# An encoder layer's key stage: first key weights and first key tile loaded in halves

## The diff under test

Key weights and key tile 0 are each loaded as two halves of four channel blocks, in the order first half of the weights, first half of the tile, second half of the weights, second half of the tile, ahead of tile 1. Two semaphores are new. VectorE scales the first four blocks when the first half of the weights is there, TensorE multiplies them when the first half of the tile is, and ScalarE squares tile 0 when both of its halves are.

```diff
--- before.py
+++ after.py
@@ -188,6 +188,7 @@
 
 
         c_loaded, xq_loaded, ck_loaded, kw_loaded = sem("c_loaded"), sem("xq_loaded"), sem("ck_loaded"), sem("kw_loaded")
+        ck2_loaded, x0_loaded = sem("ck2_loaded"), sem("x0_loaded")
         xk_loaded = [sem(f"xk_loaded{i}") for i in range(NX)]
         w_loaded = [sem(f"w_loaded{i}") for i in range(NRAW)]
         invc_loaded, on_loaded, y_stored = sem("invc_loaded"), sem("on_loaded"), sem("y_stored")
@@ -386,15 +387,19 @@
         @block.sync
         def _(sp):
             sp.dma_start(gm[:], a["g_mix"]).then_inc(ck_loaded, 16)
+            first, second = slice(0, KT // 2), slice(KT // 2, KT)
+            sp.dma_start(wckR[:, first], a["w_ck"][:, first]).then_inc(ck_loaded, 16)
+            sp.dma_start(key_tokens(0)[:, first], a["x_keys"][0][:, first]).then_inc(x0_loaded, 16)
+            sp.dma_start(wckR[:, second], a["w_ck"][:, second]).then_inc(ck2_loaded, 16)
+            sp.dma_start(key_tokens(0)[:, second], a["x_keys"][0][:, second]).then_inc(xk_loaded[0], 16)
 
             for t in range(NT):
                 if t >= NX:
                     last = t - NX
                     sp.wait_ge(xsq_done, last + 1)
                     sp.wait_ge(k_done, last + 1)
-                sp.dma_start(key_tokens(t), a["x_keys"][t]).then_inc(xk_loaded[t % NX], 16)
-                if t == 0:
-                    sp.dma_start(wckR[:], a["w_ck"]).then_inc(ck_loaded, 16)
+                if t:
+                    sp.dma_start(key_tokens(t), a["x_keys"][t]).then_inc(xk_loaded[t % NX], 16)
                 if t == 1:
                     sp.dma_start(wkwR[:], a["w_kw"]).then_inc(kw_loaded, 16)
                 if t == 3:
@@ -537,9 +542,11 @@
                     pe.wait_ge(cf_done, t - 4)
                     pe.wait_ge(kf_done, t - 4)
                     pe.wait_ge(csq_done, t - 4)
-                pe.wait_ge(xk_loaded[t % NX], 16 * (t // NX + 1))
+                if t:
+                    pe.wait_ge(xk_loaded[t % NX], 16 * (t // NX + 1))
                 for k in range(KT):
                     if t == 0 and k % 4 == 0:
+                        pe.wait_ge(xk_loaded[0] if k else x0_loaded, 16)
                         pe.wait_ge(wk_scaled, k // 4 + 1)
                     ins = T.matmul(key_bank(t), key_tokens(t)[:, k], wckR[:, k], start=(k == 0), stop=(k == KT - 1))
                 ins.then_inc(k_done, 1)
@@ -905,6 +912,8 @@
 
             def tokens_squared(t):
                 act.wait_ge(xk_loaded[t % NX], 16 * (t // NX + 1))
+                if t == 0:
+                    act.wait_ge(x0_loaded, 16)
                 if t >= NSQ:
                     act.wait_ge(ksum_done, t - NSQ + 1)
                 A.activation(key_squares(t), key_tokens(t), ACT.Square).then_inc(xsq_done, 1)
@@ -1226,6 +1235,8 @@
 
             dve.wait_ge(ck_loaded, 32)
             for k in range(KT):
+                if k == KT // 2:
+                    dve.wait_ge(ck2_loaded, 16)
                 ins = V.tensor_scalar(wckR[:, k], wckR[:, k], gm[:, k:k + 1], None, ALU.mult)
                 if k % 4 == 3:
                     ins.then_inc(wk_scaled, 1)
```

## The program it belongs to

```python
def reference(x, g_mix, w_in, g_kv, w_uk, w_uv, w_pool, pool_scale, w_o,
              g_ffn, w_up, conv_w, conv_b, w_down, g_final):
    h = rmsnorm(x, g_mix[l])
    proj = h @ w_in[l]
    q, c_raw, q_idx, k_idx, w_idx, u_pool = jnp.split(proj, SPLITS, axis=-1)
    c = rmsnorm(c_raw, g_kv[l])
    a_out = dsa_attention(q, c, q_idx, k_idx, w_idx, w_uk[l], w_uv[l])
    b_out = multiscale_pool(u_pool, w_pool[l], pool_scale[l])
    x = x + jnp.concatenate([a_out, b_out], axis=-1) @ w_o[l]
    x = x + conv_glu_ffn(rmsnorm(x, g_ffn[l]), w_up[l], conv_w[l], conv_b[l], w_down[l])
    return rmsnorm(x, g_final)
```

## Where the time went without the edit

| what | value |
|---|---|
| time, median of 3 runs (lowest, highest) | 670.47 us (669.98, 672.14) |
| the profiled execution: its own time; spans of its cores | 670.87 us; 667.1 to 668.7 us |
| busy: PE, DVE, ACT, POOL | 77%, 71%, 51%, 22% of the span |
| 0 to 10 us: PE busy; DMA engines' busy share, GB/s | 0.00 us; 0.66, 187 |
| 10 to 20 us: PE busy; DMA share, GB/s | 9.33 us; 1.00, 296 |
| 20 to 30 us: PE busy; DMA share, GB/s | 7.01 us; 0.94, 299 |
| issue of the key weights' load on SyncE's queue | 0.42 us |
| chain that ended last: PE, DVE, issue | 45%, 26%, 10% of the span |

### Its profile

One profiled execution on the slowest core, in us unless ns is written; L12 is line 12 of the kernel. 1 busy time (PEld: TensorE's weight loads), 2 busy tenths in 40 slices (PEclk: granted clock), 3 DMA queues, 4 the chain that ended last, 5 costly groups with the idle time before them and its releaser, 6 DMA issues.

```text
span 668.5 us, 9445 instructions; the slowest of 8 cores (667.1 to 668.7 us)
## 1 busy us (share of the span) xinstructions
PE 514.2 (77%) x3463; PEld 467.7 (70%) x3463; DVE 472.4 (71%) x942; ACT 340.8 (51%) x608; POOL 147.7 (22%) x94
## 2 busy tenths in 40 slices
PE   3798869825655334229999999886999999999992
PEld 3798766425554323117878888785999999999991
DVE  3799787999999999988763431227766666665674
ACT  3555465845443545415565664344555555555544
POOL 1101360002650212550000000350222222321311
PEclk9897898958887555559999999997999999999997
DMA  8970220040120000020000000152555555555612
GB/s 248 295 255 11 64 63 1 0 126 33 63 64 0 0 0 1 0 95 1 1 0 1 1 2 1 32 166 63 172 184 181 189 186 177 177 188 188 190 64 63
DMA packets 18845, 59.29 MB, mean 89 GB/s; under 512 B 2928, under 2 KB 4848, under 8 KB 18672
## 3 DMA queue, kind: packets, MB, share of 16 engines
q1 hardware_dynamic: 18800, 58.70, 28.2%
HBM read 57.65 MB, written 1.05 MB: 88 GB/s over the span
## 4 chain that ended last, share of the span: by engine, by line
PE 45%; DVE 26%; issue 10%; ACT 5%; DMA 1%; POOL 1%; DVEq 0%; ACTq 0%; POOLq 0%
PE ps L858 9%; PE ps L518 8%; PE ps L520 8%; PE ps L519 8%; DVE junk L1377 8%; PE ps L785 5%; PE ps L773 3%; DVE early_bias L1416 2%; DVE rank L1495 1%; DVE prob L1595 1%; ACT ps L997 1%; DVE drop L1402 1%; DVE scB L1368 1%; DMA wraw<-in_w_up 1%; PE ps L639 1%
## 5 line engine op out<-in xcount | busy, mean ns | idle before, releaser
L452 POOL TENSOR_TENSOR wL<-wraw,wH 128x1024 fp32r<-128x1024 f32 x42 | 104.8, 2500 | 362.7 <-ACT wH L894 357.9
L894 ACT ACTIVATE wH<-wraw 128x1024 fp32r<-128x1024 f32 x86 | 89.0, 1053 | 42.2 <-PE ps L520 25.0
L518 PE MATMUL ps<-h2H,wL 128*128 128x260 f32 x352 | 100.6, 286 | 6.7 <-DVE h2L L1654 6.5
L520 PE MATMUL ps<-h2H,wH 128*128 128x260 f32 x352 | 100.0, 284 | 0.0
L519 PE MATMUL ps<-h2L,wH 128*128 128x260 f32 x352 | 99.9, 284 | 0.0
L684 PE MATMUL ps<-cnt,G 128*128 128x1 f32 x68 | 17.5, 326 | 79.5 <-DVE junk L1377 79.5
L684 PEld LDWEIGHTS ps<-cnt,G 128*128 128x128 f32 x68 | 14.6, 267 | 88.3 <-DVE junk L1377 84.5
L518 PEld LDWEIGHTS ps<-h2H,wL 128*128 128x128 f32 x352 | 66.6, 189 | 7.6 <-issue 6.9
L519 PEld LDWEIGHTS ps<-h2L,wH 128*128 128x128 f32 x352 | 66.8, 190 | 0.0
L520 PEld LDWEIGHTS ps<-h2H,wH 128*128 128x128 f32 x352 | 66.8, 190 | 0.0
L544 PE MATMUL ps<-wckR,xraw 128*128 128x192 f32 x256 | 50.8, 359 | 17.0 <-DVE wckR L1229 10.2
(11 more groups left out here) (311 smaller groups left out, 1309.2 us busy)
## 6 DMA issues: line engine op xcount, KB each, us to landing
wraw<-in_w_up SPq DMA_DIRECT2D x44, 512.0 KB, 4.6
wraw<-in_w_down SPq DMA_DIRECT2D x22, 512.0 KB, 4.1
xraw<-in_x_keys SPq DMA_DIRECT2D x16, 512.0 KB, 9.0
wraw<-in_w_in SPq DMA_DIRECT2D x12, 512.0 KB, 4.6
wraw<-in_w_o SPq DMA_DIRECT2D x8, 512.0 KB, 4.0
xq<-in_xq SPq DMA_DIRECT2D x1, 1168.0 KB, 13.9
wckR<-in_w_ck SPq DMA_DIRECT2D x1, 768.0 KB, 7.4
invc<-in_inv_count SPq DMA_DIRECT2D x1, 520.0 KB, 6.1
```

The lines of the kernel that those rows point to most:

```text
L452: G_.tensor_tensor(part_lo(u), raw(u), f(part_hi(u)), ALU.subtract).then_inc(w_lo_pool, 1)
L518: T.matmul(out, aL, bH, start=start, stop=False)
L520: return T.matmul(out, aH, bH, start=False, stop=stop)
L894: A.activation(part_hi(u), raw(u), ACT.Copy).then_inc(w_hi, 1)
```

## On the chip

New time over old: 1.0036, so close to no change.

The kernel with the change took 673.84 us (median of 8 runs), the kernel before beside it 671.26 us: 1.0036 times, 95% interval 1.0021 to 1.0052. It is slower by about 2.4 us. The profiled execution took 674.49 us. The forecast was 670.7 us, range 669.0 to 672.1 us.

The account below looks back on a forecast made before the run. The prediction took VectorE, held by the landing of xq, to bound the key stage: 3 us won at the start, 3 us lost in waits, 0 to +0.5 us from loads, so 670.5 + 0.2 = 670.7 us, range 669.0 to 672.1 us.

Parts of the forecast that it names:

- TensorE and VectorE start some 3 us earlier: Kernel start: with 640 KB needed first instead of 1,280 KB, VectorE starts some 3 us earlier, and TensorE with it.
- The wait for tile 4 absorbs it: TensorE's 2.99 us wait until 27.41 us only grows with an earlier start; tile 4 lands up to 0.84 us later.
- VectorE, by the landing of xq, carries the stage: Key stage: own tokens xq land at 19.27 us as before; VectorE then runs from 22.40 to 29.69 us without pause.
- the sum of zero: Key stage: the 3 us won at the start are lost again in the waits at 22.40 and 27.41 us.
- The sum: 3 us won, 3 us lost, 0 to 0.5 us from the loads: Whole kernel: start gain lost in the waits at 22.40 and 27.41 us, loads add 0 to +0.5 us: 670.7 us.
- The strongest way to slower: Halved loads, limited by queue issues, land xq and tile 4 2 to 2.5 us later: 672.8 us; slower given 0.08.

## Looking back

### Why the prediction was wrong

**The main cause.** The change lets TensorE start at 7.6 instead of 10.2 us, and with that early start its granted clock falls far more often to 0.81 of full speed, a level between its two usual ones of 1.2 and 2.4 GHz, through the key stage. On the slowest core of the profile it was 0.81 from 40 to 75 us, where it was 1.00 before; a tile's products took 3.42 instead of 2.85 us, TensorE was busy for all of those 35 us instead of 29.3, and the last group of keys was ready 4.25 us later (78.17 against 73.92 us). That core is 672.7 us long, the one before 668.0 us. The kernel ends with its slowest core, so some low-clock cores in most runs are enough: when the comparison was repeated, such cores (a mean granted clock under 0.85 over the run, which in the profiles only cores at 0.81 through the key stage have) took 670.28 us on average, the others 668.34 us, and the slowest core was one of them in 10 of 11 runs of the change and 9 of 27 of the kernel before. Three comparisons show that it is the early work of TensorE, and not the loads. With the halved loads kept and only TensorE's first product held back to 10.4 us the kernel took 0.9998 times the time before (0.9987 to 1.0010), with 2 of 96 low-clock cores. With the loads of before and only 3.5 us of extra products at 6.6 us it took 1.0026 times (1.0013 to 1.0038), with 35 of 96. With the change itself it was 59 of 88, and in the kernel before beside it 20 of 216.

The Trainium skill, "TensorE: Matmul & The Clock Gate", section "Seeing it yourself", describes a peak-current limiter that takes a whole die (four cores) to 13/16 of 2.4 GHz (1.95 GHz) once a third core of that die runs dense matmuls. The level of 0.81 in these rows agrees; that it is this limiter that acts here, no run shows. That it takes the whole die does not hold here in every run: with the extra products, cores 4 and 5 had a granted clock of 0.81 from 40 to 75 us, cores 6 and 7 of the same die 0.95. Nor does it come each time that all cores run the products: no core of the profile before had it from 40 to 75 us. Nor does the page's budget of 1.95 GHz for dense matmuls on all cores hold for all of this kernel: from 400 to 660 us, through the feed-forward, the slowest core had 0.99 with TensorE busy for 247 of 260 us.

**Point by point.**

- *TensorE and VectorE start some 3 us earlier, by the proportion of 640 to 1,280 KB.* Right in size: 2.6 us for TensorE, 3.1 us for VectorE on average. For VectorE it is partly luck, as it waits only for the first half of the weights, 384 KB, by which the same proportion gives 4.9 us (an estimate).
- *The wait for tile 4 absorbs it, and tile 4 lands no earlier and at most 0.84 us later.* Right for the landing: its products start at 26.84 us on average, before at 26.98 us. The wait was taken to do nothing else. But behind it the products ran at a granted clock of 0.50 for a while on all eight cores (4.29 to 5.49 us), before on five (the other three took 2.87 us). Cores without the low clock were no longer for it.
- *VectorE, by the landing of xq, carries the stage, and xq stays.* The landing was right (squares start at 19.02 us against 18.81 us), and on cores without the low clock the sum of zero holds: in the repeated comparison they took 668.34 us with the change and 668.36 us without. The step "VectorE carries the stage" can hold only at full clock. At 0.81, TensorE carries it, busy for all 35 us from 40 to 75 us.
- *The sum: 3 us won, 3 us lost, 0 to 0.5 us from the loads.* This is the step that failed. It took the durations of TensorE's products as fixed and put a change of its granted clock at nothing, without a reason. The missing term: a core that falls to 0.81 is about 2 us longer (670.28 against 668.34 us in the same runs), with 5.4 of eight cores there in a run instead of 0.7.
- *The strongest way to slower: xq and tile 4 land 2 to 2.5 us later, 672.8 us.* The size was near, the mechanism wrong. With TensorE held back from tile 4's products to 30.64 us in the kernel before, the kernel did become slower by 0.4%, so a late tile 4 alone can cost that much, but the change does not take this way: xq and tile 4 came when they came before.

The profile before could not show the missing term directly: no core of it has 0.81 from 40 to 75 us. It did show that TensorE had little to give there, busy for 29.3 to 32.2 of the 35 us from 40 to 75 us on all cores, so that TensorE a fifth slower (2.85 to 3.42 us for a tile) would fill and end the stage.

**What stays open.** Why work some 3 us earlier makes the low clock more frequent was not found out. A longer standstill before tile 4 is not the reason: with tile 4's products held back by 3.7 us in the kernel before, 12 of 96 were low-clock cores, and on the slowest core of the profile after, the clock was 0.81 already from 15.6 to 22 us, ahead of that standstill. With the early start kept and tile 4 loaded some 5 us earlier, 37 of 88 were low-clock cores (3.4 of 8 in a run), but the time was back at 1.0002 times. The extra products made the kernel slower with only 2.9 of 8, so the fewer low-clock cores hardly explain it, and slack that TensorE gained by the earlier tile is likely; no run shows it alone.

### What to carry to other kernels

Work of TensorE that is pulled ahead of a wait for loads gains nothing if a later load ends the stage, and it can change the clock that the rest of the stage gets. Where TensorE is busy for most of a stage on all cores (here for 29 to 32 of 35 us), ask what the stage would be with its products a fifth longer, and look at the clock of every core over several runs before believing a sum of durations. With tile 4 also loaded earlier, the early start cost nothing (1.0002 times), though low-clock cores stayed frequent; that the slack so won covers the lower clock is likely and not shown.

### What the runs showed of the hardware

- The granted clock had a third level, 0.81 of full speed, and products of the same shape took 3.42 us at it and 2.85 us at full clock, a ratio of 1.20 (1/0.81 is 1.23). Behind the wait for tile 4 the clock was 0.50 of full speed, and they took up to 5.49 us.
- It comes to some cores of a chip and not to others in the same execution, almost always to both cores of a pair (0 and 1, 2 and 3, 4 and 5, 6 and 7): of 85 low-clock cores in the runs of the change, 84 were in such pairs, and of 35 with the extra products 32. The kernel before had low-clock cores too, 20 of 216.
- TensorE's products run some 3 us earlier at the start of the kernel made it more frequent through the key stage: 59 of 88 cores with the change, 35 of 96 with 3.5 us of extra products, 2 of 96 with the same loads and the start held back.
- Its cost depends on the stage: about 2 us where TensorE has little slack, in the key stage; at most about 1 us where only the index scores had it and VectorE was busy for 57.6 of 60 us (668.91 against 667.98 us, by the mean clock of the cores).
